# One decoder layer step on eight cores: the third token tile's K and V, the reload of the mixed rows, and where attention steps stand among dense steps

## The chip, the cores and the metric

The program runs on the 8 cores of one Trainium2 chip (two dies of four cores). Each core works alone on its share: 1024 prompt tokens of one sequence, the 130 tokens ahead of them (for the window and the convolutions) and 128 sample tokens. The metric is the device time of the slowest core. Before the change three runs took 1478.27 to 1480.39 us, median 1479.51. In a core TensorE (PE) multiplies, VectorE (DVE), ScalarE (ACT) and GpSimd (POOL) do the rest, and transfers are issued by SP and by POOL.

## The reference, cut to what matters

```
h = rmsnorm(x); [q | k | v | B | C | u] = h @ w_in
A = banded attention(q, k, v)       # 16 heads, 4 kv heads, window 128, ALiBi, sink logits
y = B * dwconv3_causal(C * u)       # gated short convolution
x = x + concat(rmsnorm(A), rmsnorm(y)) @ w_out
h = rmsnorm(x); x = x + (silu(dwconv3(h @ w_gate) + b) * (h @ w_up)) @ w_down
final rmsnorm
```

The prompt part uses 128-query blocks that read their own and the previous block of keys. The sample part has 16 requests of 8 tokens, each against a 128-row cache and its own new rows.

## The kernel before, in words

The code records every operation in program order with a `Tracker`, which works out the waits. The order of the calls is therefore the order on each engine and in each of the two DMA queues (SP's, called q1 in the profile, and POOL's, q0). Nearly every line of the profile is a line of a helper (matmul L214, tensor-tensor L239, activation L235, DMA L209), so work is told apart by its place and shape.

**Start.** The tokens stand in three tiles (386, 384 and 512 columns, table `TX`). For each tile `norm1q` scales a quarter of the features (DVE, ACT) and squares it (ACT); the sums of squares are added up on DVE. `kmm` and `vmm` form K and V from the unnormalized tile, `rstd1` turns the sums into the norm factor (a matmul with ones, Ln, Exp, then tiny matmuls), and `kpost`, `vpost` apply it. `norm2` then multiplies the tile itself by that factor, in place, since Q and everything later reads the normalized tile. In the kernel before, tile 0's `norm2` (DVE) and tile 1's `rstd1` come ahead of tile 2's K and V. Q comes last: six groups of 16 matmuls in two interleaved bundles (`QA`, `QB`), then six groups by `q_task`, the last two of them for tile 0. After them DVE forms differences of the normalized tile (`plane`) and of the weights (`isums`) for a seven-product (Strassen) scheme.

**Slots and steps.** The rest of w_in runs in 14 slots, numbered 4 to 17 after their weight load. A slot (`islot`) has 14 steps: seven products (P1, P2, P6, P5, P7, P3, P4) for each of two halves of the columns, each step being 8 matmuls of 288 or 290 columns. Slots 4, 5, 7, 8 and 12, 13, 15, 16 are of kind UC (they form C*u), slots 6, 9, 14 and 17 of kind B (they multiply by the gate: 8 products on DVE, each followed by a copy and a square on ACT), and slots 10 and 11 form the second half of Q.

**Attention among the steps.** `run` is called twice, for two halves of the heads (slots 4 to 9, 84 steps, and slots 12 to 17). `att_seq` lists 40 attention steps: 16 score steps S (8 matmuls, then four exponentials on ACT and a mask on DVE), 8 PV (16 matmuls, then a division on DVE), pauses, two for the halo (HS, HP), and for the samples SS, SS and SP. After each dense step `run` takes as many attention steps as a target says; the target grows evenly and reaches 40 at `keep` steps before the end (6 in the first pass, 13 in the second). Postponed parts stand in `early` and are called by `duty` some steps later. When all is done `run` calls the functions in `hook`, one after each step: `rA_pre` (norm factor of attention, small ACT and DVE work), then `hookB` (`rA_calc`: fp32 matmuls; `mixn`: POOL scales mixed rows; 7 `xwload`).

**Mixed rows.** `mA` holds the 16 x 128 mixed features in two halves; the first pass's half is written to DRAM (`spill`, tensor mxs) and read back into `mB` by `reload` in slot 17, at steps 6 and 10, when the planes lying there are done with. w_out (`wo_mm`) then reads `mA` and `mB`; `wo_post` adds the input x, which comes by `xwload` (tensor xw). `precast` turns a later weight into f16 in DRAM (tensor wcs) by a DMA on POOL's queue, one after each of slots 4 to 8 and 12 to 16; four w_out weights come back from wcs on SP's queue.

Of the kernel before, what the change touches and what calls it, by code (L numbers as in the profile page):

```python
# [328 lines left out]
def build_nc(same_engine_sync=True):  # L329
    nc = bass.Bass("TRN2", target_bir_lowering=False)  # L330
    with ExitStack() as es:
# [352 lines left out]

        def q_task(qc, t, si):
            a, b = TX[t]
            a = max(a, 128)
            ps = psb[nb()]
            for k in range(16):
                T.mm(ps[:, 0:b - a], wk(si, k, qc % 2), hT[:, k, a:b], start=(k == 0), stop=(k == 15))  # L690

            def post():
                T.copy("act", QT[:, qc % 4, a - 128:b - 128], ps[:, 0:b - a])
            return post
# [48 lines left out]
        zero(3)
        for q in range(4):
# [14 lines left out]
        for q in range(4):  # L759
            for bank, qc, t in QA:  # L760
                qmm(bank, qc, t, q)
            if q == 0:
                rstd1(2, 4)
                for pc in range(2):
                    kpost(pc, pc, 2)
                T.dma("sp", kw_d, kf.rearrange("p a b -> p (a b)"))
                for k0 in (0, 4, 8, 12):
                    norm2(2, "dve", k0, k0 + 4)
                for v in V2:
                    vpost(*v)  # L770
                T.dma("sp", vw_d, vf.rearrange("p a b -> p (a b)"))
        for qa in QA:
            qpost(*qa)
        for q in range(4):
            for bank, qc, t in QB:
                qmm(bank, qc, t, q)
        for qb in QB:
            qpost(*qb)
# [4 lines left out]
        dbank["i"] = 3
        for t in (1, 2, 0):
            for qc in (2, 3):
                q_task(qc, t, 3)()
            if t == 1:
                plane(0, 1, 1, 0)
                plane(0, 5, 3, 1)
# [1361 lines left out]
```

How the kernel before makes its waits and increments, by code:

```python
    def emit(self):  # L161
# [7 lines left out]
        def wait(eng, sem, val):  # L169
            key = (eng, id(sem))
            if water.get(key, 0) >= val:
                return
            water[key] = val
            self.eobj[eng].wait_ge(sem, val)
# [9 lines left out]
            if op.dma is not None and op.prev_same_sem is not None:  # L184
                p = self.ops[op.prev_same_sem]
                need.append((p.dsem, p.dval))
            need = [(sm, v) for (sm, v) in need if water.get((eng, id(sm)), 0) < v]
            own = need.pop() if (need and op.dma is None and self.fold) else None
            for sm, v in need:
                wait(eng, sm, v)
            inst = op.fn()
            if own is not None:
                water[(eng, id(own[0]))] = own[1]
                inst._wait_ge(own[0], own[1])
            if op.dma is not None:
                inst.then_inc(op.dsem, 16)
            elif op.sig:
                inst.then_inc(self.csem[eng], 1)
        for q in self.qsem:
            for slot in range(self.nq):
                j = self.qlast[q][slot]
```

## Time and profile before

| What | Value |
|---|---|
| median of 3 runs | 1479.51 us |
| profiled execution | 1481.69 us, span of its slowest core (1) 1480.6 us |
| spans of the eight cores in it | 1461.2 to 1480.6 us |
| PE, DVE, ACT, POOL busy on core 1 | 95%, 66%, 40%, 35% of the span |
| start up to slot 4 | 0 to 112.4 us |
| first pass, slots 4 to 9 | 112.4 to 227.5 us |
| slots 10 and 11 | 227.5 to 254.6 us |
| second pass, slots 12 to 17 | 254.6 to 376.7 us |
| w_out, first half of the columns | to 471.0 us |

All times of views are from the first instruction of core 1, unless a core is named. A busy PE can be a slow one: the clock that the throttle granted is given beside it, 1.00 being 2.4 GHz and 0.50 being 1.2 GHz. The slots' limits are read from POOL's weight loads and from the count of matmuls (112 dense ones in a slot).

### The profile page before, as it was taken

How to read it: one execution, taken by the hardware profiler on the slowest of the kernel's cores; microseconds unless marked ns; L12 is line 12 of the kernel's file. 1: busy time of each engine (PE TensorE's matmuls, PEld its weight loads, DVE VectorE, ACT ScalarE, POOL GpSimd, SP SyncE). 2: the span in 40 equal slices, each digit the busy share in tenths (PEclk: the TensorE clock that was granted, in tenths of full speed). 3: DMA queues.
4: the chain of work that ended last, by engine and by line, in shares of the span. 5: the costliest groups of instructions: out<-in, count | busy, mean ns of one | idle time of the engine just before them, and what ended most of it. 6: DMA issues, size and time to landing. Idle time of an engine off the chain costs nothing.

```text
span 1480.6 us, 27762 instructions; the slowest of 8 cores (1461.2 to 1480.6 us)
## 1 busy us (share of the span) xinstructions
PE 1403.4 (95%) x11266; PEld 1060.6 (72%) x11266; DVE 973.2 (66%) x1610; ACT 597.8 (40%) x1330; POOL 514.4 (35%) x580
## 2 busy tenths in 40 slices
PE   7899899998699999999999999999999999999994
PEld 5557677766477777777777777777777777777453
DVE  4877674676343675877667767667667665566868
ACT  2525664564233324344344344344344222222245
POOL 1102332333373512322322322222213555466456
PEclk9899999999799999999999999999999999999997
DMA  9885897679975731965665666676433877484506
GB/s 214 198 144 66 117 128 120 98 104 136 246 199 151 184 98 58 188 148 115 134 155 116 134 155 116 134 156 132 80 76 91 299 214 196 76 239 83 107 1 256
DMA packets 51760, 209.59 MB, mean 142 GB/s; under 512 B 5488, under 2 KB 22384, under 8 KB 42096
## 3 DMA queue, kind: packets, MB, share of 16 engines
q0 software_dynamic: 15408, 98.92, 42.3%
q1 hardware_dynamic: 36224, 108.91, 23.3%
q8 instruction: 88, 1.44, 0.4%
q14 instruction: 40, 0.33, 0.1%
HBM read 267.51 MB, written 58.86 MB: 220 GB/s over the span
## 4 chain that ended last, share of the span: by engine, by line
PE 79%; DVE 8%; DMA 5%; ACT 4%; POOL 1%; issue 1%; SPq 1%; DVEq 0%; POOLq 0%; ACTq 0%
PE psb L214 79%; DVE arena L239 6%; ACT arena L235 3%; DMA arena<-mxs 2%; DMA arena<-dcs 2%; DVE arena L258 2%; POOL arena L239 1%; DMA arena<-win 1%; SPq L209 1%; DMA arena<-wd 1%; DVE arena L251 0%; ACT arena L263 0%; PE psb L218 0%; POOL arena L209 0%; DVE arena L273 0%
## 5 line engine op out<-in xcount | busy, mean ns | idle before, releaser
L214 PE MATMUL psb<-arena 128*128 128x288 f16 (+7 forms) x11194 | 1401.1, 287 | 64.1 <-DVE arena L239 36.6
L214 PEld LDWEIGHTS psb<-arena 128*128 128x128 f16 (+2 forms) x11194 | 1055.6, 99 | 404.8 <-issue 29.6
L239 POOL TENSOR_TENSOR arena<-arena 128x288 f32<-128x288 f32 (+11 forms) x440 | 446.9, 1038 | 474.8 <-ACT arena L235 217.0
L239 DVE TENSOR_TENSOR arena<-psb,arena 128x288 f32<-128x288 f32 (+13 forms) x780 | 341.2, 453 | 361.1 <-PE psb L214 342.6
L239 DVE TENSOR_TENSOR arena<-arena 128x1024 f16<-128x1024 f16 (+16 forms) x619 | 484.2, 795 | 121.2 <-ACT arena L235 44.3
L263 ACT COPY arena<-psb 128x288 f32<-128x288 f32 (+3 forms) x587 | 230.2, 399 | 531.2 <-PE psb L214 486.9
L235 ACT ACTIVATE arena<-arena 128x1184 f32<-128x1184 f32 (+15 forms) x377 | 281.8, 783 | 236.7 <-DVE arena L239 198.7
L258 DVE SCALAR_TENSOR_TENSOR arena<-arena 128x1184 f32<-128x1184 f32 (+3 forms) x123 | 163.0, 1342 | 1.2 <-ACT arena L235 0.4
L209 POOL DMA_DIRECT2D arena<-wu x19 | 10.1, 532 | 238.8 <-PE psb L214 225.5
L235 ACT ACTIVATE arena<-psb,arena 128x256 bf16<-128x256 f32 (+6 forms) x171 | 67.9, 481 | 58.9 <-PE psb L214 58.7
L209 POOL DMA_DIRECT2D arena<-wg x19 | 11.2, 588 | 130.2 <-PE psb L214 130.2
L209 POOL DMA_DIRECT2D arena<-win x30 | 16.6, 567 | 110.2 <-PE psb L214 60.8
L263 ACT CAST arena<-psb 128x512 f16<-128x512 bf16 (+5 forms) x34 | 17.3, 509 | 40.1 <-PE psb L214 33.8
L251 DVE TENSOR_SCALAR arena<-arena 128x386 f16<-128x386 f32 (+3 forms) x52 | 18.3, 418 | 15.9 <-DMA arena<-xt 13.4
L263 ACT COPY arena<-arena 128x32 f32<-128x32 f32 (+1 forms) x140 | 24.6, 206 | 0.0
L209 POOL DMA_DIRECT2D arena<-wd x24 | 13.5, 566 | 4.5 <-PE psb L214 4.1
L218 PE MATMUL psb<-arena 128*128 128x128 bf16 (+1 forms) x72 | 6.7, 213 | 0.0
L218 PEld LDWEIGHTS psb<-arena 128*128 128x128 bf16 (+1 forms) x72 | 5.2, 97 | 1.3 <-issue 0.5
L235 ACT ACT_TABLE_LOAD x3 | 3.8, 1283 | 3.8 <-PE psb L214 2.7
L258 DVE SCALAR_TENSOR_TENSOR arena<-psb,arena 128x8 f32<-128x8 f32 (+2 forms) x12 | 3.6, 330 | 2.0 <-PE psb L214 2.0
L273 DVE RECIPROCAL arena<-arena 128x8 f32<-128x8 f32 (+1 forms) x20 | 3.9, 196 | 0.7
L209 POOL DMA_DIRECT2D dcs<-wd x8 | 4.0, 506 | 0.0
(15 smaller groups left out, 17.2 us busy)
## 6 DMA issues: line engine op xcount, KB each, us to landing
arena<-wg POOLq DMA_DIRECT2D x19, 1024.0 KB, 8.6
arena<-wu POOLq DMA_DIRECT2D x19, 1024.0 KB, 9.5
acs<-arena SPq DMA_DIRECT2D x16, 1008.0 KB, 6.7
arena<-acs SPq DMA_DIRECT2D x16, 1008.0 KB, 15.0
arena<-win POOLq DMA_DIRECT2D x14, 1024.0 KB, 11.8
arena<-wd POOLq DMA_DIRECT2D x16, 768.0 KB, 9.0
arena<-wcs SPq DMA_DIRECT2D x10, 1024.0 KB, 12.1
arena<-x2s SPq DMA_DIRECT2D x16, 576.0 KB, 15.2
```

The source lines that it names most:

```text
L209: return self.add(q, lambda: eo.dma_start(out=out, in_=in_), [in_, *after], [out, *wr], dma=q)
L214: return self.add("pe", lambda: nc.tensor.matmul(out, lhsT, rhs, start=start, stop=stop, **kw), [lhsT, rhs], [out])
L218: return self.add("pe", lambda: nc.tensor.transpose(out, in_, ident), [in_, ident], [out])
L235: return self.add("act", lambda: nc.scalar.activation(out=out, in_=in_, func=func, **kw), rd, wr)
L239: return self.add(eng, lambda: eo.tensor_tensor(out=out, in0=in0, in1=in1, op=op), [in0, in1], [out])
L251: return self.add(eng, lambda: eo.tensor_scalar(out=out, in0=in0, scalar1=s1, scalar2=s2, op0=op0, **kw), rd, [out])
L258: return self.add(eng, lambda: eo.scalar_tensor_tensor(out=out, in0=in0, scalar=scalar, in1=in1, op0=op0, op1=op1), rd, [out])
L263: return self.add("act", lambda: nc.scalar.copy(out=out, in_=in_), [in_], [out])
L273: return self.add("dve", lambda: nc.vector.reciprocal(out=out, in_=in_), [in_], [out])
```

## The change

1. `norm1q` no longer adds the squares; `sqadd` and `sqfold` do, later in DVE's order. Tile 2's K and V start right behind tile 1's. Tile 1's `rstd1` stands behind the first quarter of tile 2, tile 0's `norm2` in its second and third quarter, tile 1's in its fourth. `q_task` and its counter of banks are gone; Q of the first two tiles comes ahead of tile 2's `rstd1`, `kpost` and `norm2`, and four groups of Q for tile 2 come last.
2. In slot 17 the 7 `xwload` stand behind both reloads (step 11) and no longer in `hookB`. The copy to f16 that followed slot 16 follows slot 9.
3. `samp_PV`'s end is cut in two (`fin`, `fin2`, called 1 and 3 steps later), `rA_pre` is cut in two, and the hook list has empty entries, so that its parts stand some steps apart.
4. `run` takes weights: a step of slots 4, 5, 7, 8 (12, 13, 15, 16) counts 1.0, one of slots 6, 9 (14, 17) 0.5; the last `keep` steps count 0. The first pass still has keep=6, the second has 21.

```diff
-            if q == 0:
-                T.act(S4[t], x[:, 0:4, :], AF.Square)
-            else:
-                T.act(Sq[t][q % 2], x[:, 4 * q:4 * q + 4, :], AF.Square)
-                T.tt("dve", S4[t], S4[t], Sq[t][q % 2], ALU.add)
-            if q == 3:
-                T.tt("dve", S4[t][:, 0:2, :], S4[t][:, 0:2, :], S4[t][:, 2:4, :], ALU.add)
-                T.tt("dve", S4[t][:, 0, :], S4[t][:, 0, :], S4[t][:, 1, :], ALU.add)
+            T.act(S4[t] if q == 0 else Sq[t][q % 2], x[:, 4 * q:4 * q + 4, :], AF.Square)
+
+        def sqadd(t, q):
+            T.tt("dve", S4[t], S4[t], Sq[t][q % 2], ALU.add)
...
-        rstd1(1, 6, 256, 192)
-        for k0 in (0, 4, 8, 12):
-            norm2(0, "dve", k0, k0 + 4)
-        for pc in range(2):
-            kpost(4 + pc, pc, 1)
-        for v in V1:
-            vpost(*v)
         zero(2)
         zero(3)
         for q in range(4):
...
-            norm2(1, "dve", 4 * q, 4 * q + 4)
+            if q == 0:
+                sqadd(1, 3)
+                sqfold(1)
+                rstd1(1, 6, 256, 192)
+            elif q == 1:
+                for pc in range(2):
+                    kpost(4 + pc, pc, 1)
+                for v in V1:
+                    vpost(*v)
+                norm2(0, "dve", 0, 4)
+                norm2(0, "dve", 4, 8)
+            elif q == 2:
+                norm2(0, "dve", 8, 12)
+                norm2(0, "dve", 12, 16)
+                sqadd(2, 1)
+            else:
+                for k0 in (0, 4, 8, 12):
+                    norm2(1, "dve", k0, k0 + 4)
+                sqadd(2, 2)
+                sqadd(2, 3)
+                sqfold(2)
...
+        qrun(((5, 2, 0), (7, 3, 0), (6, 2, 1)))
+        rstd1(2, 4)
+        for pc in range(2):
+            kpost(pc, pc, 2)
...
+        for k0 in (0, 4, 8, 12):
+            norm2(2, "dve", k0, k0 + 4)
...
+        qrun(((5, 3, 1),))
         plane(0, 4, 3, 1)
         plane(1, 4, 3, 1)
+        plane(0, 1, 1, 0)
+        plane(0, 5, 3, 1)
+        qrun(((0, 0, 2), (1, 1, 2)))
         wload(6)
         sl4 = isums(4)
...
+        qrun(((6, 2, 2), (7, 3, 2)))
+        plane(1, 1, 1, 0)
+        plane(1, 5, 3, 1)
...
                             if s == 17 and i in (6, 10):
                                 reload((i - 6) // 4)
+                            if s == 17 and i == 11:
+                                for _ in range(7):
+                                    xwload(0)
...
-                                if s not in (9, 10, 11):
+                                if s not in (10, 11, 16, 17):
                                     precast()
...
-                early.append([1, samp_PV(pr)])
+                while trq:
+                    trq.pop(0)[1]()
+                f1, f2 = samp_PV(pr)
+                early.append([1, f1])
+                early.append([3, f2])
...
-                tgt = min(m, ((i + 1) * m + n - keep - 1) // max(1, n - keep))
+                tgt = min(m, math.ceil(m * sum(wts[:i + 1]) / tot - 1e-9))
...
-        run(0, bdense(4, 0), keep=6)
+        run(0, bdense(4, 0), keep=6, wts=WTS)
...
-        run(1, bdense(12, 4), keep=13, hook=[lambda left: rA_pre(), hookB])
+        run(1, bdense(12, 4), keep=KEEP, wts=WTS, hook=[lambda left: rA_pre(), None, None, lambda left: rA_pre2(), None, None, hookB])
```

Three places in the order of the instructions follow, each first of before and then of the change (lines of the change stand 2 lower in the file).

SP's queue around the reload: mxs is the mixed rows, xw the input tiles, wcs the f16 copies, x2s the sums that w_out writes.

```order
L209 DMA mxs<-arena 128x1154 x8
L209 DMA arena<-xw 128x578 x7
L209 DMA arena<-mxs 128x2x1154 x4
L209 DMA arena<-xw 128x578 x4
L209 DMA arena<-wcs 128x4096 x4
```
```order
L211 DMA mxs<-arena 128x1154 x8
L211 DMA arena<-mxs 128x2x1154 x4
L211 DMA arena<-xw 128x578 x11
L211 DMA arena<-wcs 128x4096 x4
L211 DMA x2s<-arena 256x1x289
```

The four reloads now stand ahead of all eleven input tiles; seven stood ahead of them.

PE from the last Q of tile 1 or 2 to the first step of slot 4: 258 columns are a group of tile 0, 384 of tile 1, 512 of tile 2; a single 512 with four 128x1 is tile 2's `rstd1`.

```order
L214 MATMUL psb<-arena 128x512 x8
L214 MATMUL psb<-arena 128x384 x4
L214 MATMUL psb<-arena 128x512 x8
L214 MATMUL psb<-arena 128x384 x32
L214 MATMUL psb<-arena 128x512 x32
L214 MATMUL psb<-arena 128x258 x32
L214 MATMUL psb<-arena 128x290 x8
```
```order
L216 MATMUL psb<-arena 128x258 x32
L216 MATMUL psb<-arena 128x384 x16
L216 MATMUL psb<-arena 128x512
L216 MATMUL psb<-arena 128x1 x4
L216 MATMUL psb<-arena 128x384 x16
L216 MATMUL psb<-arena 128x512 x64
L216 MATMUL psb<-arena 128x290 x8
```

All four groups of tile 2 now end the start, behind `rstd1` and one group of tile 1; two groups of tile 0 ended it.

PE in slot 6 from its step 7 on (290 and 288 columns are dense steps, 128x128 x8 is a score step S).

```order
L214 MATMUL psb<-arena 128x288 x8
L218 MATMUL psb<-arena 128x128 x4
L214 MATMUL psb<-arena 128x128 x8
L214 MATMUL psb<-arena 128x290 x8
L214 MATMUL psb<-arena 128x288 x8
L214 MATMUL psb<-arena 128x128 x8
L214 MATMUL psb<-arena 128x290 x8
L214 MATMUL psb<-arena 128x288 x8
L214 MATMUL psb<-arena 128x128 x8
L214 MATMUL psb<-arena 128x290 x8
L214 MATMUL psb<-arena 128x128 x8
L214 MATMUL psb<-arena 128x288 x8
```
```order
L216 MATMUL psb<-arena 128x288 x8
L216 MATMUL psb<-arena 128x128 x8
L216 MATMUL psb<-arena 128x290 x8
L216 MATMUL psb<-arena 128x288 x8
L216 MATMUL psb<-arena 128x290 x8
L216 MATMUL psb<-arena 128x288 x8
L216 MATMUL psb<-arena 128x128 x8
L216 MATMUL psb<-arena 128x290 x8
L216 MATMUL psb<-arena 128x288 x8
```

Four score steps stood in the last seven steps of the slot, two stand there now.

## Rows read from the trace of the kernel before

**Rows 1.** The page's first line.

```profile
span 1480.6 us, 27762 instructions; the slowest of 8 cores (1461.2 to 1480.6 us)
```

**Rows 2.** Whom PE waited for, core 1: us in total, times, longest.

```profile
PE psb L214 <- DVE arena L239: 36.6, 12, 9.3
```

**Rows 3.** PE's timeline, core 1: start us, us, what, count, [idle before].

```profile
359.02 10.76 PE L214 MATMUL psb<-arena 2*128 2x2 f32 x68 [5.42 <-DVE arena L239]
370.12 6.60 PE L214 MATMUL psb<-arena 128*128 128x290 f16 x52 [0.33 <-ACT arena L263]
386.00 12.83 PE L214 MATMUL psb<-arena 128*128 128x289 f16 x72 [9.28 <-DVE arena L239]
404.10 66.93 PE L214 MATMUL psb<-arena 128*128 128x289 f16 x516 [5.28 <-DVE arena L239]
```

**Rows 4.** The same of core 2, w_out's first half.

```profile
381.65 76.48 PE L214 MATMUL psb<-arena 128*128 128x289 f16 x588 [5.80 <-DVE arena L239]
```

**Rows 5.** Spans and mean granted clock of cores 1 and 2.

```profile
core 1: 1480.6 us, clock 0.973
core 2: 1461.2 us, clock 0.982
```

**Rows 6.** Stretches of core 1: slots 5, 6, 9, 11, 13, 14 and 17.

```profile
core 1: us, PE busy (x) PEld busy (x) DVE busy (x) ACT busy (x) POOL busy (x), PEclk, DMA share, GB/s
...
131.00:147.00 16.00, 16.00 (x166) 11.95 (x165) 12.10 (x23) 10.48 (x28) 3.75 (x9) 1.00 1.09 133
147.00:173.00 26.00, 21.23 (x191) 15.12 (x189) 18.27 (x39) 18.66 (x47) 9.08 (x10) 0.87 0.65 94
...
206.50:227.50 21.00, 17.86 (x179) 13.48 (x179) 16.66 (x34) 14.44 (x37) 8.29 (x14) 1.00 0.75 103
...
241.00:254.60 13.60, 13.60 (x112) 10.72 (x111) 5.07 (x10) 3.20 (x8) 0.43 (x1) 1.00 0.99 152
...
272.00:291.00 19.00, 18.50 (x195) 13.88 (x193) 13.63 (x31) 11.85 (x31) 6.74 (x13) 1.00 0.90 124
291.00:317.00 26.00, 23.54 (x212) 16.12 (x210) 17.05 (x39) 17.93 (x48) 10.05 (x14) 0.87 0.79 113
...
349.00:376.70 27.70, 21.95 (x179) 17.13 (x177) 16.50 (x35) 13.44 (x35) 15.17 (x18) 0.88 0.88 150
```

**Rows 7.** SP's DMA issues: start us, us until all are issued, what.

```profile
350.99 5.51 SPq L209 DMA_DIRECT2D arena<-xw  x7
367.08 7.30 SPq L209 DMA_DIRECT2D arena<-mxs  x4
```

**Rows 8.** POOL's DMA issues.

```profile
351.28 0.51 POOL L209 DMA_DIRECT2D wcs<-wu  x1
...
379.14 1.12 POOL L209 DMA_DIRECT2D arena<-wout  x2
```

**Rows 9.** The chain of waits, the reload in it: start us, us.

```profile
373.51 28.98 DMA arena<-mxs
```

**Rows 10.** Queues in 356 to 359 us: packets, MB, share of 16 engines.

```profile
q0 software_dynamic: 51, 0.42, 86.1%
q1 hardware_dynamic: 53, 0.12, 12.2%
```

**Rows 11.** Queues in 377 to 380 us.

```profile
q1 hardware_dynamic: 415, 0.89, 98.7%
```

**Rows 12.** PE's timeline at the start.

```profile
58.07 19.80 PE L214 MATMUL psb<-arena 128*128 128x512 f16 x110 [1.81 <-DVE arena L251]
79.31 32.55 PE L214 MATMUL psb<-arena 1*128 1x1 f32 x188 [1.44 <-ACT arena L235]
```

**Rows 13.** DVE by shape, 30 to 116 us: count, busy us, mean ns, idle.

```profile
L239 DVE TENSOR_TENSOR arena<-arena 128x2048 f16<-128x2048 f16 x4 | 8.9, 2283 | 0.0
```

**Rows 14.** All engines' timeline ahead of slot 4.

```profile
106.66 6.31 DVE L239 TENSOR_TENSOR arena<-arena 128x2304 f16<-128x2304 f16 x8 [1.59 <-PE psb L214]
...
112.85 0.47 ACT L235 ACTIVATE arena<-arena 128x16 f32<-128x16 f32 x3 [0.57 <-DVE arena L239]
```

More of the change, by code:

```diff
@@ L1 @@
+import math
 import numpy as np
@@ L555, in norm1q, with sqfold @@
                     T.ts("dve", hT[:, k, a:b], x[:, k, :], col(V_GA + k), None, ALU.mult)
[L556 to L563 removed]
+            T.act(S4[t] if q == 0 else Sq[t][q % 2], x[:, 4 * q:4 * q + 4, :], AF.Square)
+        def sqadd(t, q):
+            T.tt("dve", S4[t], S4[t], Sq[t][q % 2], ALU.add)
+        def sqfold(t):
+            T.tt("dve", S4[t][:, 0:2, :], S4[t][:, 0:2, :], S4[t][:, 2:4, :], ALU.add)
+            T.tt("dve", S4[t][:, 0, :], S4[t][:, 0, :], S4[t][:, 1, :], ALU.add)
         def rstd1(t, bank, o_=0, step=512):
@@ L677, in qmm @@
             for k in range(4 * q, 4 * q + 4):
-                T.mm(psb[bank][:, 0:b - a], wk(2, k, qc), hT[:, k, a:b], start=(k == 0), stop=(k == 15), skip=True)
+                T.mm(psb[bank][:, 0:b - a], wk(2 + qc // 2, k, qc % 2), hT[:, k, a:b], start=(k == 0), stop=(k == 15), skip=True)
         def qpost(bank, qc, t):
@@ L683, in qpost @@
             T.copy("act", QT[:, qc, a - 128:b - 128], psb[bank][:, 0:b - a])
[L685 to L694, printed above, removed]
         def flush(p):
@@ L707, in build_nc @@
             norm1q(0, q)
+            if q > 1:
+                sqadd(0, q - 1)
             for pc in range(2):
@@ L711, in build_nc @@
                 warm(20)
+        sqadd(0, 3)
+        sqfold(0)
         zero(2)
@@ L726, in build_nc @@
             norm1q(1, q)
+            if q > 1:
+                sqadd(1, q - 1)
             for pc in range(2):
@@ L758, in build_nc, with qrun @@
         wload(5)
[L759 to L778, printed above, removed]
+        def qrun(qb):
+            for x in qb:
+                for q in range(4):
+                    qmm(*x, q)
+                qpost(*x)
+        QA = ((5, 0, 0), (7, 1, 0), (6, 0, 1), (4, 1, 1))
+        for x in ((0, 1), (2, 3)):
+            for q in range(4):
+                for i in x:
+                    qmm(*QA[i], q)
+            for i in x:
+                qpost(*QA[i])
+        qrun(((5, 2, 0), (7, 3, 0), (6, 2, 1)))
+        rstd1(2, 4)
+        for pc in range(2):
+            kpost(pc, pc, 2)
+        T.dma("sp", kw_d, kf.rearrange("p a b -> p (a b)"))
+        for k0 in (0, 4, 8, 12):
+            norm2(2, "dve", k0, k0 + 4)
+        for v in V2:
+            vpost(*v)
+        T.dma("sp", vw_d, vf.rearrange("p a b -> p (a b)"))
+        qrun(((5, 3, 1),))
         plane(0, 4, 3, 1)
         plane(1, 4, 3, 1)
+        plane(0, 1, 1, 0)
+        plane(0, 5, 3, 1)
+        qrun(((0, 0, 2), (1, 1, 2)))
         wload(6)
         sl4 = isums(4)
[L783 to L789, printed above, removed]
-                for f in sl4[:3]:
-                    f()
-            elif t == 2:
-                plane(1, 1, 1, 0)
-                plane(1, 5, 3, 1)
-                plane(0, 6, 2, 5)
-                plane(1, 6, 2, 5)
+        for f in sl4[:3]:
+            f()
+        qrun(((6, 2, 2), (7, 3, 2)))
+        plane(1, 1, 1, 0)
+        plane(1, 5, 3, 1)
+        plane(0, 6, 2, 5)
+        plane(1, 6, 2, 5)
         sl4[3]()
@@ L985, in fin, with fin2 @@
                 T.act(R, R, AF.Exp, scale=-1.0)
+            def fin2():
                 T.tt("dve", F, X[:, :], R, ALU.mult)
@@ L1000, in fin @@
                 T.tt("pool", aS, aS, sq4[:, :, 3, :], ALU.add)
-            return fin
+            return fin, fin2
         ibank = {"i": 0}
@@ L1197, in duty, with run @@
                 e[1]()
-        def run(pr, dense, keep=2, hook=None):
+        def run(pr, dense, keep=2, hook=None, wts=()):
             seq = att_seq(pr)
@@ L1203, in run @@
             si = 0
+            wts = wts[:n - keep] + [0.0] * keep
+            tot = sum(wts)
             for i, d in enumerate(dense):
@@ L1219, in run @@
                 if hook and si == m and not early and not trq:
-                    hook.pop(0)(i - n)
+                    (hook.pop(0) or (lambda left: None))(i - n)
             assert not hook
@@ L1249, in reload @@
                       after=[("mxs", 0, 1, (4 * j + k) * 128 * NC, (4 * j + k + 2) * 128 * NC)])
+        WTS = ([1.0] * 28 + [0.5] * 14) * 2
+        KEEP = 21
         load_cache(0)
-        run(0, bdense(4, 0), keep=6)
+        run(0, bdense(4, 0), keep=6, wts=WTS)
         for k in range(8):
@@ L1272, in rA_pre, with rA_pre2 @@
             T.act(rAc[0:2, 0:1], lnA[0:2, 0:1], AF.Exp, scale=-0.5)
+        def rA_pre2():
             dg = Af[0]
@@ L1293, in hookB @@
         def hookB(left):
-            assert -14 <= left <= -8, left
+            assert -18 <= left <= -8, left
             rA_calc()
@@ L1297, in hookB @@
             mixn("pool", 4, 8, rA, 577, 866)
-            for _ in range(7):
-                xwload(0)
         def mixn(eng, k0, k1, r, a, b):
```

7 lines of the change are left out of this document (removed).

## The prediction

> **What bounds the kernel now.** The page's first line [rows 1] gives the span of the slowest core, 1480.6 us; its execution took 1481.69 us, 2.2 us over the median of the runs, and I sum against the execution. Next the waits of PE: DVE is who it waited for longest, 36.6 us in only 12 waits [rows 2]. Few long waits must have places, so the third view is PE's timeline. Three of them stand close together [rows 3]: 5.42 us ahead of the fp32 matmuls at 359.02 (the norm factor of attention), 9.28 us ahead of 386.00 and 5.28 us ahead of 404.10, both in w_out's beginning. The same on core 2 [rows 4]: there w_out starts at 381.65 and has no second wait. Core 2 has the shortest span, 1461.2 us [rows 5], and its first half of w_out ends 12.9 us before core 1's (458.13 against 471.03): most of what parts the cores is this one place. Behind it core 1 takes 1009.6 us more, core 2 1003.1, and the change touches nothing there. Last the stretches by slot [rows 6], which show waits too short or too slow for the list of waits.
>
> **Reload and w_out's beginning.** Slot 17 ends on core 1 at 370.12 + 6.60 = 376.72 (call it T); the first half of w_out ends at 404.10 + 66.93 = 471.03, 94.3 us later [rows 3]. Why so late: seven input tiles are issued at 351, the four reloads at 367 to 374 behind them [rows 7], and a copy to f16 has been put on POOL's queue at 351.28 [rows 8]. While both queues have work, q0 takes 86.1% of the DMA engines' time and q1 12.2% [rows 10]; so q1's tiles are not through when the reloads join it, and the last reload lands at 402.5 [rows 9]. Alone, q1 moves 0.89 MB in 3 us [rows 11], 0.30 MB/us.
>
> The packets explain the split: 51 against 53 [rows 10], equal turns with unequal packets. The Trainium skill says so too ("DMA: Bandwidth & Descriptors", section "Queues, rings and completion order"): each DMA engine goes round the queues that have work, one packet at a time. That rule speaks against a part of the change: a better place in SP's queue is worth nothing while POOL's queue has work, and by it the sum would hold only if the copy leaves too. It does leave (to slot 9), so the rule's other result is a rival below and not the sum.
>
> After the change q1 is empty at slot 17's step 6. A dense step takes 13.6 / 14 = 0.97 us (slot 11, which has no attention [rows 6]), so the first two reloads are issued 8 steps, 7.8 us, before T and the last two 3.9 us before. Four of 577 KB (1154 columns, 2 bytes, 2 rows, 128 partitions: 0.59 MB) are 2.36 MB, 7.9 us at 0.30 MB/us: landed at about T + 1. The two w_out loads reach q0 2.4 us after T (379.14) [rows 8]. Then DVE finishes slot 17 and scales the rows; I let w_out start at T + 3. From there core 2's 76.48 us [rows 4] follow: 79.5 us against 94.3, a gain of **14.8**. Bounds: core 2's own gap of 5.80 stays, 82.3, gain 12.0; no gap, gain 17.8. The eleven input tiles now come behind the reloads; `wo_post` needs the first some 16 us after w_out's start (128 matmuls of 121 ns), and before q0 becomes busy q1 has some 5 us for 1.5 MB, five tiles. I cost that at nothing; if q0's share holds from T on (0.12 MB in 3 us), eleven tiles (578 columns, 0.30 MB each, 3.3 MB) wait for q0's end, and up to 8 us come back.
>
> **Attention among the slots.** Slot 11 does 112 matmuls in 13.6 us, slot 5 does 166 in 16.0 at full clock [rows 6]: an attention matmul costs (16.0 - 13.6) / 54 = 44 ns. By that, slot 6 (191) should take 17.1 and takes 26.0; slot 9 (179) 16.5 and 21.0; slot 14 (212) 18.0 and 26.0; slot 17 (179) 16.5 and 27.7. The three B slots that carry full attention and the slot with the hook lose 8.9 + 4.5 + 8.0 + 11.2 = 32.6 us; slot 13, the worst of kind UC, loses 1.7 (19.0 against 17.3). In slots 6 and 14 ACT is busy 18.7 and 17.9 us, longer than PE's need, and after the wait PE runs slow: the granted clock is 0.87 there, 0.88 in slot 17.
>
> With the weights, slot 6 has 3 score steps instead of 4, well apart, and no PV; slot 14 has 2 instead of 4; slot 9 keeps SP only; slot 17 none. `rA_pre` (DVE, ACT) comes steps ahead of its matmuls, so the 5.42 goes; nothing else is late there, as POOL's sums are done two steps earlier. I leave 2 + 3 (SP's wide matmuls and its Ln and Exp) + 1.5 + 2.5 (fp32 matmuls) = 9 us of loss in them: gain 23.6. The price: slots 4, 5, 12, 13 and 16 get 8 to 10 steps where they had 7 to 8, with score steps in neighbouring dense steps, where the next S waits for the last one's exponentials. No row shows that density; I put another 1.4 us on each of the five (the row nearest is slot 13's 1.7), 7 us. Net gain **16.6**. Bounds: nothing paid, 23.6; half of slot 14's loss on four of them, 16, net 7.6.
>
> **Start.** Tile 2's K and V no longer wait behind `rstd1`, four `norm2` and `kpost` of the earlier tiles (the 1.81 at 58.07 [rows 12]); PE starts them some 8 us earlier (an estimate: five pieces of DVE's work and a norm factor lie no longer ahead of them), but DVE has the same work and paces their last quarter, so I let them end near 69 instead of 77.9. Then seven groups of Q at 0.42 ns a column (121 ns / 289): four of 258 and three of 384 columns, 14.7 us, so `rstd1` at about 84. Now comes the new wait: `norm2` of tile 2, 8.9 us of DVE [rows 13], lay beside 192 matmuls of Q without stopping PE (32.55 us, x188 [rows 12]). It now starts only after `rstd1` and `kpost`, near 87.5, and the one group of 384 left covers 2.6 us. The first group of tile 2 runs quarter by quarter behind it until about 97; three more of 3.4 us: Q ends near 108 instead of 111.86. Even that is not gained. DVE's planes took 6.31 us from 106.66 [rows 14] and lay beside Q of tile 0; now they wait for the last Q, start 1.7 us before its end, and the Exp of the sinks on ACT, with all attention behind it, comes 4.5 us after Q's end where it came 1.0 after (112.85). 3.9 gained, 3.5 given back, and a PE that stops there runs slow afterwards. I take **-1.5**, bounds -5 (two slow stretches) and +4 (the planes hidden). The copy now behind slot 9 shares q0 with the loads for slots 12 to 14; it costs nothing while those land within two slots (27 us), and 3 us at most otherwise.
>
> **Sum.** 14.8 + 16.6 - 1.5 = 29.9 us off 1481.7 is 1451.8; less the 2.2 us by which the profile lies over the median: **1450 us**. Own range: 1439 to 1460, the parts' bounds taken together by halves.
>
> **Rivals.**
> - *Reload still starved.* If q0 still moves a w_out load when the reloads are issued, they get 0.04 MB/us and w_out waits as on core 1. For: slot 16's w_out load goes on the same queue. Against: it is issued some 17 us before, with no copy behind it. Then the first term is about 2, time 1463.
> - *Denser UC slots give it back.* The five slots lose some 3.5 us each instead of 1.4 more, and SP and the end lose 2 more: net 4 to 6 in the second term, time 1461. For: ACT has about 15 us of work in a slot of 10 steps of some 18 us. Against: slot 13 had three near score steps and lost 1.7.
> - *Slower.* Slots 4, 5, 12, 13 and 16 each take a stop of slot 6's kind (8.9), 44 us instead of 7. That decides from four such stops on: 1450 + 37 = 1487. For: score steps at three consecutive dense steps in slots 12 and 13. Against: those stops stood among the gate's copies and squares on ACT, which UC slots don't have.
> - *The change doesn't do it*: the steps move, but all cores come to the same end through another transfer; 1479.
>
> **How the numbers follow.** Forecast 0.62, starved 0.13, dense 0.17, slower 0.05, nothing 0.03. A measurement of this kernel can tell 0.2%, 3 us. Faster by more than that: the first three and little else, 0.93; within 0.02; slower 0.05. The range for 8 in 10 takes in the forecast and both weaker gains: 1439 to 1464.
>
> **What would show it.** In the profile of the changed kernel: the first w_out matmul within 4 us of slot 17's end, no second wait there, and the chain of waits without mxs; the cores closer together. Stretches of slots 6, 14 and 17 at 18 to 20 us and clock 1.00. No wait of 5 us before the fp32 matmuls. At the start a wait of PE for DVE within Q (near 90 us), then one for ACT at slot 4's second S, and slot 4 beginning near 108. Wrong it would be if w_out's beginning shows waits for the input tiles (xw), if UC slots take over 21 us, or if slot 4 begins after 112.

## The result and the profile after: 1472.74 us, half a per cent less

The changed kernel takes 1472.74 us (median; before, beside it, 1479.95), a ratio of 0.9944 with a 95% interval of 0.9929 to 0.9960. The forecast was 1450, range 1439 to 1464: the sign was right, three quarters of the gain are missing. The profiled execution took 1477.43 us. In it cores 2 and 3 have a granted clock of 0.81 from 162 to 322 us, where the others have 1.00 but for stops; such a stretch is found on other cores and in other kernels too, so slots are compared on cores that have none.

The spans and mean granted clocks of four cores of the changed kernel, which answer to [rows 1, 5]:

```profile
core 1: 1467.6 us, clock 0.984
core 2: 1473.9 us, clock 0.968
core 3: 1476.4 us, clock 0.967
core 4: 1461.5 us, clock 0.985
```

Core 1, at 1480.6 us the slowest before, has lost 13.0. Its waits and PE's timeline at the end of slot 17 and in w_out's first half answer to [rows 2, 3] (columns as there; the helper that was line 214 is line 216 now):

```profile
PE psb L216 <- DVE arena L241: 22.4, 17, 6.3
PE psb L216 <- ACT arena L237: 16.9, 19, 3.6
...
PE psb L216 <- ACT arena L265: 6.9, 6, 2.5
```

```profile
368.01 16.38 PE L216 MATMUL psb<-arena 2*128 2x2 f32 x128 [0.50 <-DVE arena L241]
385.83 4.10 PE L216 MATMUL psb<-arena 128*128 128x289 f16 x28 [1.45 <-DVE arena L241]
391.16 71.15 PE L216 MATMUL psb<-arena 128*128 128x289 f16 x560 [1.23 <-POOL arena L241]
```

The waits for DVE have fallen (36.6 us before [rows 2]); those for ACT's activations have risen in number and in sum. The same line of before, core 1:

```profile
PE psb L214 <- ACT arena L235: 12.4, 11, 4.3
```

W_out's beginning came out as forecast. The stop ahead of the fp32 matmuls is 0.50 us instead of 5.42. Slot 17 ends at 368.01 + 16.38 = 384.39, w_out's first half at 391.16 + 71.15 = 462.31: 77.9 us where it was 94.3. SP's issues show one half of why (answering to [rows 7]): the reloads now have nothing ahead of them. The other half, that no copy stands in POOL's queue beside them, is tested below (*e4_copy_back*).

```profile
375.00 5.59 SPq L211 DMA_DIRECT2D arena<-mxs  x4
380.65 7.39 SPq L211 DMA_DIRECT2D arena<-xw  x11
```

The start shows the new stop that was forecast, and its cause. Core 1, timelines of PE, DVE and ACT: the planes on DVE begin at 109.95, the sinks' Exp waits for what DVE does behind them, and slot 4's second S waits for ACT.

```profile
117.65 0.29 PE L216 MATMUL psb<-arena 64*128 64x128 f16 x1 [3.60 <-ACT arena L237]
```

```profile
109.95 4.10 DVE L241 TENSOR_TENSOR arena<-arena 128x2304 f16<-128x2304 f16 x3 [2.49 <-PE psb L216]
116.10 0.47 ACT L237 ACTIVATE arena<-arena 128x16 f32<-128x16 f32 x3 [3.83 <-DVE arena L241]
```

What was not forecast are the slots of kind UC. Stretches of core 4: slots 4, 6, 8, 11, 12, 13, 14 and 17, answering to [rows 6] (columns as there):

```profile
108.65:132.19 23.54, 19.50 (x181) 13.68 (x180) 15.54 (x31) 10.69 (x31) 3.19 (x3) 0.85 0.36 54
150.96:169.64 18.68, 17.93 (x166) 13.08 (x164) 14.27 (x31) 12.58 (x32) 5.03 (x9) 1.00 0.74 114
189.49:212.43 22.94, 19.54 (x199) 14.02 (x196) 16.58 (x35) 12.03 (x32) 6.33 (x9) 0.93 0.71 93
243.76:257.57 13.81, 13.81 (x114) 10.88 (x112) 5.17 (x10) 3.20 (x8) 0.55 (x1) 1.00 1.01 126
257.57:278.84 21.27, 18.46 (x190) 13.19 (x188) 11.88 (x27) 11.53 (x33) 5.07 (x6) 1.00 0.71 110
278.84:303.14 24.30, 22.09 (x214) 15.44 (x212) 17.20 (x33) 14.74 (x38) 9.00 (x12) 0.93 0.89 130
303.14:320.42 17.28, 16.35 (x171) 12.38 (x168) 13.54 (x24) 11.22 (x29) 5.39 (x8) 1.00 0.81 123
360.21:377.75 17.54, 16.95 (x136) 13.32 (x134) 13.17 (x24) 9.53 (x23) 12.10 (x13) 1.00 0.65 158
```

Slots 6, 14 and 17 are at 17.3 to 18.7 us and clock 1.00, where the prediction asked for 18 to 20. But 8, 12 and 13 took 16.7, 17.7 and 18.4 before and take 21 to 24 now; over 21 was its sign of being wrong. The table has each slot from its first dense matmul to the next slot's (112 dense matmuls each), on one core without a stretch at 0.81; the last three columns belong to the experiments.

| slot, us | before, core 1 | changed, core 4 | e5b_hold, core 3 | e8b_all, core 6 | e9, core 1 |
|---|---|---|---|---|---|
| 4 | 17.2 | 23.5 | 20.5 | 17.0 | 16.5 |
| 5 | 17.0 | 18.8 | 17.8 | 17.8 | 17.0 |
| 6 (B) | 24.7 | 18.7 | 20.3 | 19.8 | 22.6 |
| 7 | 17.4 | 19.8 | 20.9 | 18.6 | 18.4 |
| 8 | 16.7 | 22.9 | 20.3 | 20.3 | 16.7 |
| 9 (B) | 20.7 | 17.4 | 17.4 | 17.4 | 20.7 |
| 10, 11 | 27.7 | 27.7 | 27.7 | 27.7 | 27.7 |
| 12 | 17.7 | 21.3 | 18.0 | 17.9 | 17.1 |
| 13 | 18.4 | 24.3 | 21.0 | 21.0 | 17.5 |
| 14 (B) | 24.3 | 17.3 | 17.9 | 17.4 | 22.6 |
| 15 | 17.0 | 20.2 | 19.1 | 19.3 | 17.0 |
| 16 | 20.1 | 19.6 | 19.5 | 18.5 | 20.1 |
| 17 (B) | 24.8 | 17.5 | 17.5 | 17.5 | 24.8 |
| all | 263.8 | 269.1 | 257.9 | 250.4 | 258.9 |

Slots 6, 9, 14 and 17 win 23.6 us. The seven slots of kind UC behind slot 4 lose 22.5, slot 4 loses 6.4. On the chip of the last three columns the changed kernel takes the same: 269.1 on core 3 of *c_after*.

### The profile page after: what moved, and what is told of

The parts are those of the page before. It is cut to its first block, busy times and chain, and to the rows that moved or that the text cites. A ratio compares the mean times of both kernels' runs of the same rounds, so it can differ in the third digit from the quotient of the medians.

```text
span 1476.4 us, 27759 instructions; the slowest of 8 cores (1460.8 to 1476.4 us)
## 1 busy us (share of the span) xinstructions
PE 1415.2 (96%) x11266; PEld 1065.4 (72%) x11266; DVE 978.1 (66%) x1610; ACT 598.5 (41%) x1330; POOL 515.9 (35%) x580
## 3 DMA queue, kind: packets, MB, share of 16 engines
q1 hardware_dynamic: 36224, 108.91, 25.5%
## 4 chain that ended last, share of the span: by engine, by line
PE 84%; DVE 8%; ACT 3%; DMA 2%; issue 1%; POOL 1%; DVEq 0%; POOLq 0%; ACTq 0%
PE psb L216 84%; DVE arena L241 7%; ACT arena L237 2%; POOL arena L241 1%; DVE arena L260 1%; DMA arena<-win 1%; DMA arena<-wg 1%; DMA arena<-wd 1%; ACT arena L265 0%; DVE arena L253 0%; PE psb L220 0%; DVE arena L275 0%; POOL arena L211 0%; POOL arena L279 0%; DVEq L176 0%
## 5 line engine op out<-in xcount | busy, mean ns | idle before, releaser
L216 PE MATMUL psb<-arena 128*128 128x288 f16 (+6 forms) x11194 | 1412.8, 289 | 48.1 <-DVE arena L241 16.7
L241 DVE TENSOR_TENSOR arena<-arena 128x1024 f16<-128x1024 f16 (+15 forms) x619 | 486.3, 798 | 93.0 <-ACT arena L237 40.2
L237 ACT ACTIVATE arena<-arena 128x1184 f32<-128x1184 f32 (+16 forms) x377 | 282.1, 782 | 238.3 <-DVE arena L241 199.0
L211 POOL DMA_DIRECT2D arena<-win x30 | 16.6, 571 | 132.2 <-PE psb L216 81.8
L211 POOL DMA_DIRECT2D arena<-wg x19 | 11.2, 588 | 128.2 <-PE psb L216 128.2
L265 ACT CAST arena<-psb 128x512 f16<-128x512 bf16 (+5 forms) x34 | 17.1, 505 | 49.0 <-PE psb L216 45.6
L253 DVE TENSOR_SCALAR arena<-arena 128x386 f16<-128x386 f32 (+3 forms) x52 | 19.2, 435 | 16.7 <-DMA arena<-xt 16.7
L211 POOL DMA_DIRECT2D arena<-wd x24 | 13.5, 564 | 4.5 <-PE psb L216 4.1
## 6 DMA issues: line engine op xcount, KB each, us to landing
arena<-wg POOLq DMA_DIRECT2D x19, 1024.0 KB, 11.2
arena<-wd POOLq DMA_DIRECT2D x16, 768.0 KB, 12.1
```

The costliest lines, as they stand in the source:

```text
L211: return self.add(q, lambda: eo.dma_start(out=out, in_=in_), [in_, *after], [out, *wr], dma=q)
L216: return self.add("pe", lambda: nc.tensor.matmul(out, lhsT, rhs, start=start, stop=stop, **kw), [lhsT, rhs], [out])
L237: return self.add("act", lambda: nc.scalar.activation(out=out, in_=in_, func=func, **kw), rd, wr)
L241: return self.add(eng, lambda: eo.tensor_tensor(out=out, in0=in0, in1=in1, op=op), [in0, in1], [out])
L253: return self.add(eng, lambda: eo.tensor_scalar(out=out, in0=in0, scalar1=s1, scalar2=s2, op0=op0, **kw), rd, [out])
L265: return self.add("act", lambda: nc.scalar.copy(out=out, in_=in_), [in_], [out])
```

## The experiments

**The parts, one at a time.** Theory A: two attention steps in neighbouring dense steps wait for one pair of PSUM banks (PSUM is the memory that PE writes its results to). Theory B: the tenth copy, now behind slot 9, makes weights late. Theory C: the start is what was lost.

*e1_reload_only*: the kernel before with the two edits of the reload.

```diff
+                            if s == 17 and i == 11:
+                                for _ in range(7):
+                                    xwload(0)
...
-                                if s not in (9, 10, 11):
+                                if s not in (10, 11, 16, 17):
...
-            for _ in range(7):
-                xwload(0)
```

> The kernel before with one part of the change alone: the seven input tiles issued behind the reloads, and the copies left out behind slots 16 and 17 and taken up behind slot 9. Theory A (the new spread of attention gives back what it wins, since two attention steps that follow each other must wait for one pair of PSUM banks): slot 17's end to the end of w_out's first half takes 78 us as in the changed kernel, 16 us less than before on the slowest core, slots 4 to 9 and 14 to 17 take what they took; 1464 to 1467 us, the upper end if the copy behind slot 9 delays slot 13's weights. Theory B (what fails is the copy behind slot 9, which slows the weight loads of slots 12 to 14): slots 12 to 14 take 6 us more than before, 1470. Theory C (the loss is the new start): as A, 1464.

Measured: 0.9940 of before (0.9887 to 0.9992); cores' spans 1461 to 1468 us. On core 1 w_out's first half ends 78.4 us after slot 17, so this term needs no other part of the change:

```profile
374.76 5.46 PE L214 MATMUL psb<-arena 128*128 128x288 f16 x43
...
387.43 71.15 PE L214 MATMUL psb<-arena 128*128 128x289 f16 x560 [1.24 <-POOL arena L239]
```

The whole change has no more (0.9944): start and spread together have won nothing. But slot 12 takes 24.31 us instead of 17.7, more than A said; slots 12 to 14 together take 5.4 more, near B's 6. Core 1 in slot 12, DVE's timeline and PE's:

```profile
266.22 2.50 DVE L239 TENSOR_TENSOR arena<-arena 128x1024 f16<-128x1024 f16 x4 [7.36 <-DMA arena<-win]
```

```profile
267.57 0.40 PE L214 MATMUL psb<-arena 128*128 128x65 bf16 x4 [3.21 <-DVE arena L239]
```

DVE waits for slot 13's weights (for their sums), and the first PV's normalization stands behind that on DVE. These weights landed 26.6 us after their issue, before 15.4.

*e2_start_only*: the kernel before with the new start.

> The kernel before with the new start alone (third tile's K and V ahead, Q regrouped, planes later). Theory A: slot 4's second score step waits 3.6 us for the sinks' Exp and PE runs at half clock behind it, slot 4 takes 23 us instead of 17, and it begins no earlier: 1483 to 1487 us. Theory B: the start is worth the 1 to 4 us by which Q ends earlier: 1477. Theory C: the start is the whole of what was lost, slot 4 and its followers some 10 us longer: 1490.

Measured: 1.0025 (0.9984 to 1.0067), unclear by itself. Slot 4 takes 22.6 us on core 3 and begins at 108.5 to 112.1 on the eight cores, where it began at 112.3 to 114.7: 2.8 earlier in the mean, 5.4 longer. A's number, and C is wrong: the slots behind it take what they took.

*e3_spread_only*: the kernel before with the weights, the earlier end of attention and its pieces.

```diff
-        run(0, bdense(4, 0), keep=6)
+        run(0, bdense(4, 0), keep=6, wts=WTS)
...
-        run(1, bdense(12, 4), keep=13, hook=[lambda left: rA_pre(), hookB])
+        run(1, bdense(12, 4), keep=KEEP, wts=WTS, hook=[lambda left: rA_pre(), None, None, lambda left: rA_pre2(), None, None, hookB])
```

> The kernel before with the weights, the earlier end of attention and its end in pieces alone. Theory A: slots 6, 9, 14 and 17 take 19, 17.5, 17.5 and 17.5 us (22 less than before), the slots of kind UC 20 to 22 us more together; the time stays within 4 us of the kernel before, 1480. Theories B and C: the spread wins what was forecast, 16 us, and 1464 comes out, since neither the copy nor the new start is in it.

Measured: 1.0097 (1.0050 to 1.0143), slower, beyond what any theory said. Slots 4 to 17 take 265.6 us on core 4 instead of 263.8: the spread wins nothing, as A says, with neither the copy's new place nor the start in it. What comes on top stands in PE's timeline of core 4, in the chain of waits and among POOL's issues:

```profile
404.22 16.06 PE L216 MATMUL psb<-arena 128*128 128x289 f16 x105 [27.20 <-DVE arena L241]
```

```profile
368.57 34.11 DMA arena<-mxs
```

```profile
360.79 0.51 POOL L211 DMA_DIRECT2D wcs<-wu  x1
```

Slot 17 is 7 us shorter, but here it is the second of the four reloads that lands at 402.68, where the last one landed at 402.5 before [rows 9]; the last now lands at 408.0. The slots ahead take longer, so slot 16's copy is put on POOL's queue at 360.79 instead of 351.28 [rows 8] and lands at 383.0 instead of 373.2, while the reloads are issued at the same time as before. So without the reload's part, what slot 17 wins becomes a wait at its end, and the wait is longer than that.

*e4_copy_back*: the changed kernel, its tenth copy behind slot 16 again.

```diff
-                                if s not in (10, 11, 16, 17):
+                                if s not in (9, 10, 11, 17):
```

> The changed kernel with its tenth copy to f16 put back from behind slot 9 to behind slot 16. Theory A: slot 12's wait of 2.5 us for the sums of late weights goes, slots 12 and 13 gain 2 to 3 us and no more; the reloads share the DMA engines with that copy again, w_out's beginning waits 8 to 14 us for them as before, so the time is above the changed kernel's by 5 to 12 us: 1478 to 1485. Theory B: slots 12 to 14 fall back to what they took before, 12 us less, and what the reload loses is made up: 1470 to 1474. If the place in SP's queue alone were what counted, w_out would still begin on time and the time be 1470.

Measured: 1.0079 of before (1.0044 to 1.0114), 1485.9 us at best, above the range of either theory. Slots 12 and 13 take 21.6 and 25.5 us on core 6: the copy is not what they lose by, and B falls. W_out stops twice again on core 4, although the reloads are ahead of the input tiles:

```profile
394.70 12.02 PE L216 MATMUL psb<-arena 128*128 128x289 f16 x72 [9.94 <-DVE arena L241]
411.35 66.59 PE L216 MATMUL psb<-arena 128*128 128x289 f16 x516 [4.63 <-DVE arena L241]
```

So the place in SP's queue is worth nothing while POOL's queue has a copy in it. The Trainium skill's rule ("DMA: Bandwidth & Descriptors", section "Queues, rings and completion order": engines go round the queues that have work, a packet at a time) agrees.

**Parting the neighbours.** Core 4 of the changed kernel at the start of slot 12, PE and ACT: S at steps 0, 1 and 2. Each S waits for the Exp of the one before, and ACT waits for PE in between (0.15, 0.44): neither is full, they take turns on banks 6 and 7.

```profile
260.71 1.65 PE L216 MATMUL psb<-arena 64*128 64x128 f16 x16 [0.41 <-ACT arena L237]
261.10 1.57 ACT L237 ACTIVATE arena<-psb,arena 128x256 bf16<-128x256 f32 x4 [0.15 <-PE psb L216]
262.73 4.52 PE L216 MATMUL psb<-arena 64*128 64x128 f16 x44 [0.36 <-ACT arena L237]
263.11 1.57 ACT L237 ACTIVATE arena<-psb,arena 128x256 bf16<-128x256 f32 x4 [0.44 <-PE psb L216]
```

`ab2` gives attention banks 6 and 7, and only at steps 5 to 10 every other time a pair that dense work leaves free. Where neighbours have different pairs (S at 7.10 and 7.11, steps 10 and 11 of slot 7) the trace shows no wait. Taking a dense step at 0.97 us and an attention matmul at 44 ns, nine steps right behind another on the same pair (5.2, 8.11, 12.1, 12.2, 12.12, 13.1, 13.2, 13.12, 16.1) lose 0.7 to 2.7 us each, with two slow steps behind 8.11 13.3 in all. The 14.6 in the texts below counts step 13.11 too, which is slow behind another stop (13.9). In the UC slots two more such neighbours are not in the list: 15.5, which lost 0.5, and 4.1, which waits for the sinks. *e5_hold* and *e5b_hold* add a rule to `run`:

```diff
+        def held(i, what):
+            pair = not (5 <= cur["i"] <= 10 and cur["last"])
+            return (pair and ev["pair"] >= i - 1
+                    or what == "PV" and i < ev["S"] + 3
+                    or what == "SP" and i < ev["SS"] + 2)
...
                 while si < tgt:
+                    if seq[si] is not None:
+                        if used or held(i, seq[si][0]):
+                            break
```

The rule has more in it than the pair: one attention step at most in a dense step, PV three steps behind its last S, SP two behind SS. In the order of the changed kernel these others would move one step (PV at 15.9); where S comes later by the rule, they hold PV back too. What they are worth by themselves was not run.

> The changed kernel with one more rule for the spread and the same weights: of attention's steps one at most is taken in a dense step, and none that would use PSUM banks 6 and 7 in a dense step whose predecessor used them (it is taken one step later); PV keeps three steps from its last S. Theory A (neighbours on one pair of banks): the stops at steps 5.2, 8.11, 12.1, 12.2, 12.12, 13.1, 13.2, 13.12 and 16.1, with what runs at half clock behind them 14.6 us on core 4, go; slots 5, 8, 12, 13 and 16 take 17, 18.5, 18.5, 20 and 18.5 us; 1457 to 1462 us. Theory D (density itself: ACT and DVE have more work in such a slot than fits beside its matmuls): the waits stand at other steps, the slots keep 19 to 24 us; 1469 to 1474.

> The changed kernel with the rule that parts neighbours on PSUM banks 6 and 7, once more beside the changed kernel itself. Theory A: 9 to 15 us less than the changed kernel on this chip. Theory D (density itself): within 3 us of it.

Measured: first 0.9700 of before (0.9662 to 0.9738), on a chip where the kernel before took 1516 us and the profiles of this group show a granted clock of 0.81 on most cores for the first 200 us and more. The kernel before lost 37 us there, so the ratios of this chip don't tell what an edit is worth. Then, beside the changed kernel itself (*c_after*) on another chip, 0.9871 (0.9826 to 0.9916) against 0.9899 (0.9841 to 0.9958). These two ratios don't part them: in both profiled executions the slowest cores have a stretch at 0.81.

> The changed kernel itself, as the measure for the three others on this chip. Both theories: 0.6% less than the kernel before; slots 4 to 17 take 266 to 272 us where the clock is at its full level, with stops at steps 4.1, 8.11, 12.1, 12.2, 13.1, 13.2.

The six cores without it (0 to 3, 6 and 7 in both) do: spans of 1460.5 to 1467.7 us, mean 1462.0, in c_after, and of 1446.0 to 1457.7, mean 1451.8, in e5b_hold: 10 us for that rule alone, as A has it. The one execution of each in which no core's mean clock is under 0.98 took 1467.7 and 1457.7. Of the table's difference of 11.2 the seven UC slots have 10.3 and slot 4 3.1, while slots 6 and 14 lose 2.2. Slots 12 and 13 of core 3:

```profile
252.00:269.96 17.96, 17.74 (x191) 12.98 (x188) 11.14 (x28) 10.28 (x30) 4.65 (x6) 1.00 0.71 112
269.96:290.93 20.97, 19.69 (x207) 14.45 (x205) 15.28 (x32) 13.83 (x36) 8.17 (x12) 1.00 0.92 144
```

Slot 12 has as many matmuls as in the changed kernel and takes 17.96 instead of 21.27 us. D (density itself) is wrong there. It keeps what is left, mostly in slots 7, 8, 13 and 15 (the seven are 12.2 us over before), where ACT and DVE are late for reasons that were not taken apart: slots 8, 13 and 16 were to take 18.5, 20 and 18.5 us and take 20.3, 21.0 and 19.5.

**The new stop at the start.** *e6_sinks_first* moves the sinks' sums and Exp ahead of Q's last two groups, so ahead of the last planes.

```diff
+        T.tt("dve", ST, ST, cfv(C_SK, 16), ALU.add)
+        T.act(ST, ST, AF.Exp)
...
         qrun(((6, 2, 2), (7, 3, 2)))
         plane(1, 1, 1, 0)
```

> The changed kernel with the sinks' sums and Exp (DVE, ACT) moved ahead of the last two groups of Q, so ahead of DVE's last planes. If the stop at slot 4's second score step is ACT waiting for DVE behind the planes: slot 4 takes 17.7 to 18.5 us instead of 23.5, and the time falls by 5 us to 1467. If DVE itself is late (its planes feed slot 4's steps 4 and 5), the stop only moves there: 1471 to 1473.

Measured: 0.9760 (0.9714 to 0.9806), on the chip of e5_hold. PE's timeline of core 1 at slot 4's second S:

```profile
121.05 1.13 PE L216 MATMUL psb<-arena 64*128 64x128 f16 x11 [0.20 <-ACT arena L237]
```

The 3.60 is 0.20; DVE's planes were not late. Slot 4 takes 20.55 us on this core at a mean clock of 0.81, some 16.7 at the full level (an estimate, 20.55 times 0.81); e8b_all's slot 4, at 1.00, takes 17.0.

**The copy.** *e7_reload_copy11* is e1_reload_only with `if s not in (9, 10, 16, 17)`: the copy goes behind slot 11.

> The kernel before with the reload's part alone (as in the first experiment), its tenth copy now behind slot 11 instead of slot 9. If the copy behind slot 9 cost slot 12 its 6.6 us by making slot 13's weights land 10 us later: they take 15 us again, slot 12 takes 17.7 us, and the time is 5 us below that run: 1460 to 1463. If any tenth copy in these slots costs the same, slot 14 or 15 now loses it: 1466 to 1468.

Measured: 0.9911 (0.9878 to 0.9944), same chip. Core 0's slot 12, behind the slow stretch:

```profile
272.68:290.42 17.74, 16.94 (x179) 12.46 (x176) 10.56 (x23) 10.17 (x28) 4.35 (x5) 1.00 0.71 119
```

17.74 us against 24.31: the copy's place was the cause, and slots 13 to 16 take what they took before. Its total is no guide: cores 2, 3, 6 and 7 ran w_out's beginning (393 to 480 us) at 0.81.

**All together.** *e8_all* and *e8b_all* are e5_hold with the sinks first, the copy behind slot 11, and no attention step in a B slot's last three steps or the first step of slots 7 and 15.

> The changed kernel with the rule of the first kernel of this group (and no attention step in steps 11 to 13 of slots 6, 9, 14 and 17 and the first step of slots 7 and 15, where ACT still has the gate's copies), the sinks ahead of the planes, and the tenth copy behind slot 11. Theory A: 14.6 + 5.4 + 2 us less than the changed kernel, 1448 to 1453. Theory D: 6 less at most, 1466.

> The same with the sinks ahead of the planes, the tenth copy behind slot 11 and no attention step where ACT still has the gate's copies, once more beside the changed kernel. Theory A: 16 to 22 us less than the changed kernel on this chip, 24 to 30 less than the kernel before. Theory D: 8 less than the changed kernel at most.

Measured: 0.9660 (0.9622 to 0.9698), then 0.9843 (0.9815 to 0.9872): 1462.4 to 1467.4 us in all its runs, where the changed kernel took 1467.7 at best and the one before 1474.8. The cores without a stretch at 0.81 (0, 1, 6, 7) span 1443.4 us in the mean, 18.6 less than in c_after; the other four, 1458.4 to 1461.4, set the time. So it lies below both kernels, by A's 16 to 22 us on undisturbed cores and by less at the slowest. Slot 4 and slot 12 of core 6:

```profile
110.13:127.17 17.04, 17.04 (x181) 12.69 (x180) 14.95 (x28) 10.16 (x28) 3.20 (x3) 1.00 0.48 72
248.90:266.81 17.91, 17.69 (x191) 12.94 (x188) 11.30 (x28) 10.30 (x30) 5.15 (x7) 1.00 0.84 119
```

**What the weights are worth.** *e9_old_spread_hold* is e7_reload_copy11 with the rule: old start, even spread, old end.

> The kernel before (its start, its even spread and its end of attention) with the reload's part, the tenth copy behind slot 11, and the rule that parts neighbours on PSUM banks 6 and 7. If the weights are worth what slots 6, 9, 14 and 17 show once the price in the others is gone, this is 8 to 14 us above the last kernel; slot 17 keeps 24 to 25 us and slot 14 23. If the rule alone does it and weights are worth nothing, it is within 3 us of the last kernel.

Measured: 0.9844 (0.9774 to 0.9913); the cores without a stretch at 0.81 (0, 1, 4, 5) span 1454.0 us in the mean, 10.6 above e8b_all, as the first forecast has it. The times of the runs don't show that: the ratio is e8b_all's, and the best run took 1457.0 us against 1462.4, since in all six of e8b_all some cores have a mean clock of 0.97 or less, as with a stretch, and in this one none. Slots 6, 14 and 17 of core 1:

```profile
143.14:165.78 22.64, 18.79 (x191) 13.79 (x187) 17.21 (x39) 15.97 (x41) 8.68 (x10) 1.00 0.63 107
283.90:306.55 22.65, 19.51 (x195) 13.95 (x192) 16.62 (x36) 15.30 (x40) 8.93 (x12) 1.00 0.86 120
343.69:368.46 24.77, 19.35 (x135) 15.64 (x135) 14.13 (x30) 12.98 (x34) 11.91 (x13) 0.86 0.52 127
```

Of the 8.5 us between the sums of the table's last two columns 7.2 are slot 17. The weights themselves, with the ban on a B slot's last steps, win 11 in slots 6, 9 and 14 and pay 10 in the others (0.5 of it in slot 4, where the starts differ). What stays is the earlier end in pieces.

## Why the prediction was wrong, by its steps

**Reload and w_out's beginning, -14.8: right.** 16.4 on core 1, inside 12.0 to 17.8. The tiles behind the reloads cost nothing. The rival that the reloads stay starved is wrong for this change and right for e4_copy_back, which lacks the one edit that the prediction had tied it to.

**Full slots, 23.6 before the price: right**, the tenth on core 4 by luck. The loss left in slots 6, 9, 14 and 17 is 9.0 us over 0.97 us a dense step and 44 ns an attention matmul, the 9 that the prediction left; but before it was 29.9, counted between first dense matmuls, and not 32.6, and 2.7 of the gain are 61 matmuls that went to other slots.

**"Another 1.4 us on each of the five, 7 us": this step failed.** The seven slots behind slot 4 paid 22.5 (57 more matmuls at 44 ns are 2.5 of it), and 11.8 of that in slots 7, 8 and 15, which it left out. Slots 5, 12, 13 and 16 of its five paid 10.7; slot 4 is told below. Its "8 to 10 steps" count the pauses in the list too: of real steps slots 4, 5, 12, 13 and 16 have 7, 6, 8, 8 and 3, where they had 6, 6, 6, 7 and 5. The sentence before it named the mechanism ("the next S waits for the last one's exponentials"); the size came from the wrong row. Slot 13's score steps, called near, stand two dense steps apart (1, 3, 5, 7), where the pair of banks is free again. The rows to take were the places where two S are neighbours on one pair: slot 4's second S and slot 6's last, in PE's timeline of the kernel before, core 1.

```profile
115.56 0.63 PE L214 MATMUL psb<-arena 64*128 64x128 f16 x8 [0.41 <-ACT arena L235]
```

```profile
168.19 0.29 PE L214 MATMUL psb<-arena 64*128 64x128 f16 x1 [4.33 <-ACT arena L235]
```

The first lost 0.7 us in all, as slot 12's second S did; at the second ACT also had the gate's copies. So the old trace had the mild price: nine neighbours at 0.7 us are 6.3, hardly less than the 7. They had to be counted from the order of the new program, where S stands at 12.0, 12.1 and 12.2, and taken as the least that they cost: they lost 13.3.

e5b_hold gives back 10.3 of the 22.5; the other 12.2 stay open. e8b_all gives back 13.5 with its other edits (2.3 more in slot 7, whose first step it keeps free), and its slots 4 to 17 take 250.4 us where the forecast said 263.8 - 16.6 = 247.2. That is not the weights' doing: e9_old_spread_hold, without them, is 11 us slower in slots 6, 9 and 14 and 10 faster in the others.

**Start, +1.5: right in kind.** The waits at Q (four on core 1, 93.6 to 100.2 us, of 0.43 to 1.17) and slot 4's stop came where they were said. Slot 4 began 3.2 us earlier in the mean of the cores, not 3.9, and lost 6.4 instead of 3.5, since PE ran on at half the clock; the 3.2 us that remain as a loss lie inside its bounds. Core 1's stretch right behind the stop (columns as above):

```profile
118.40:122.00 3.60, 3.60 (x20) 2.26 (x21) 1.62 (x3) 1.78 (x5) 0.00 (x0) 0.50 0.85 150
```

**The copy behind slot 9, nothing and 3 at most: wrong in the kernel before** (6.6 on core 1), nearly right in the changed one: there slots 12 and 13 take 45.6 us on core 4 and 47.9 on core 1, without it 47.1. Slot 13's weights land late there too (23.4 us after their issue on core 4); why slot 12 loses less by it was not tested.

**The sum.** On core 1: slot 4 begins 0.9 earlier, slots 4 to 17 take 8.6 more, w_out's first half ends 16.4 sooner after them, the rest takes 4.3 less: 13.0, its whole difference. Cores 2 and 3 then set the time, by their stretch at 0.81. Slots 4 to 17 take 282.8 us on core 3, 13.7 more than on core 4, a term that the prediction did not have. It is not what is missing: the 13 executions in which no core's mean clock is under 0.979 (the stretch makes it 0.967) took 1466.1 to 1474.0, 1471 in the median. Of the rivals, the denser slots are what happened. Its five slots lost 17.0 us where it has 17.5, but 6.4 of that is slot 4's wait for the sinks, and it too left out slots 7, 8 and 15.

## What to carry to other kernels

Price a denser schedule by pairs of events, not by slots: list which events follow each other on the same buffer in the new order, and give each pair the loss of such a pair in the old trace, as the least that it can cost (here 6.3 us, where 13.3 were lost). A planner that moves work needs the buffer's turnaround as a rule; a weight cannot see it. And a transfer moved "somewhere free" can be paid by the next load on its queue (behind slot 9 it was, behind slot 11 not), so look at what that load feeds.

## What the runs showed of the hardware, unexpected

In many of the profiled executions pairs of neighbouring cores (2 and 3 here, 4 and 5 in c_after) get the granted clock 0.81 for some 160 us and then 1.00 again, under work as dense. Core 3 and core 4 of the changed kernel in the same stretch, then core 3 behind it:

```profile
219.00:321.00 102.00, 98.38 (x786) 69.60 (x783) 56.19 (x107) 46.29 (x117) 25.04 (x37) 0.81 0.76 111
323.00:480.00 157.00, 148.38 (x1292) 113.71 (x1290) 90.04 (x140) 76.33 (x169) 78.18 (x66) 1.00 0.87 176
```

```profile
219.00:321.00 102.00, 96.05 (x907) 71.55 (x908) 64.22 (x124) 52.94 (x137) 29.31 (x40) 0.98 0.83 124
```

Core 3 does 786 matmuls where core 4 does 907. The Trainium skill ("TensorE: Matmul & The Clock Gate", section "Seeing it yourself") has a limiter that takes a whole die to 13/16 of the clock once three of its cores run dense matmuls, and holds it while the load lasts. The level agrees. That it takes the die and lasts does not agree in this execution, since cores 0 and 1 of the same die have 1.00 and 0.98 in that stretch and core 3 itself returns to 1.00 under load; in another of this kernel's executions (1705.90 us) cores 0 to 3 have 0.81 in the mean of the whole execution, as the page says. What starts such a stretch stays open.
